# The order of three PE steps in the attention slots of a two-layer hybrid decoder trunk

**Trace summary.** One profiled execution on the slowest core, in us unless ns is written; L12 is line 12 of the kernel. 1 busy time (PEld: TensorE's weight loads), 2 busy tenths in 40 slices (PEclk: granted clock), 3 DMA queues, 4 the chain that ended last, 5 costly groups with the idle time before them and its releaser, 6 DMA issues.

```text
span 1188.1 us, 18386 instructions
## 1 busy us (share of the span) xinstructions
PE 1170.8 (99%) x7523; PEld 1051.2 (88%) x7523; DVE 777.1 (65%) x1174; ACT 572.9 (48%) x811; POOL 60.6 (5%) x93
## 2 busy tenths in 40 slices
PE   8999999999999999999999999999999999999997
PEld 7988899999998888888889888999989988888886
DVE  6877756877545475665578777579675455766565
ACT  5655444545455355444355545453465444544443
POOL 1000002300000000000000000033000000000000
PEclk9999999999999999999999999999999999999999
DMA  7743425655654455655456444355656443665661
GB/s 238 232 142 125 160 81 178 217 164 181 214 175 142 142 177 189 200 178 191 163 153 205 142 143 139 103 173 190 213 177 209 146 142 107 228 197 177 195 207 41
DMA packets 156428, 201.31 MB, mean 169 GB/s; under 512 B 7168, under 2 KB 111928, under 8 KB 156344
## 3 DMA queue, kind: packets, MB, share of 16 engines
q1 hardware_dynamic: 155616, 199.58, 52.2%
q10 hardware_dynamic: 728, 0.55, 0.1%
HBM read 199.04 MB, written 1.08 MB: 168 GB/s over the span
## 4 chain that ended last, share of the span: by engine, by line
PE 83%; DVE 5%; issue 4%; DMA 4%; ACT 3%; POOL 1%; SPq 0%; DVEq 0%; POOLq 0%; ACTq 0%
PE psum L1138 10%; PE psum L1115 10%; PE psum L1140 10%; PE psum L1139 10%; PE psum L1127 9%; PE psum L1128 9%; PE psum L1129 9%; PE psum L1116 5%; ACT w_hi L751 2%; DMA raw<-in_w_br_ssd_dram 2%; PE psum L1322 2%; PE psum L1283 1%; PE psum L1294 1%; DVE w_lo L1468 1%; PE psum L1344 1%
## 5 line engine op out<-in xcount | busy, mean ns | idle before, releaser
L1468 DVE TENSOR_TENSOR w_lo<-raw,w_hi 128x2048 fp32r<-128x2048 f32 (+1 forms) x182 | 408.9, 2250 | 214.8 <-ACT w_hi L751 214.1
L751 ACT ACTIVATE w_hi<-raw 128x2048 fp32r<-128x2048 f32 (+1 forms) x182 | 341.7, 1879 | 151.7 <-PE psum L1140 109.7
L1127 PE MATMUL psum<-act_both,w_hi 128*128 128x256 f32 x832 | 241.0, 290 | 0.0
L1128 PE MATMUL psum<-act_both,w_hi 128*128 128x256 f32 x832 | 235.2, 283 | 0.0
L1129 PE MATMUL psum<-act_both,w_lo 128*128 128x256 f32 x832 | 235.2, 283 | 0.0
L1115 PE MATMUL psum<-act_both,w_hi 128*128 128x512 f32 x512 | 181.8, 399 | 0.0
L1127 PEld LDWEIGHTS psum<-act_both,w_hi 128*128 128x128 f32 x832 | 159.3, 191 | 1.1 <-issue 0.5
L1128 PEld LDWEIGHTS psum<-act_both,w_hi 128*128 128x128 f32 x832 | 159.4, 192 | 0.6 <-issue 0.5
L1129 PEld LDWEIGHTS psum<-act_both,w_lo 128*128 128x128 f32 x832 | 159.2, 191 | 0.0
L1116 PE MATMUL psum<-act_both,w_lo 128*128 128x256 f32 x512 | 143.7, 281 | 0.0
L1115 PEld LDWEIGHTS psum<-act_both,w_hi 128*128 128x128 f32 x512 | 96.1, 188 | 24.3 <-DVE act_both L1497 0.7
(11 more groups left out here) (262 smaller groups left out, 1962.5 us busy)
## 6 DMA issues: line engine op xcount, KB each, us to landing
raw<-in_w_in_dram SPq DMA_DIRECT2D x34, 1024.0 KB, 5.2
raw<-in_w_up_dram SPq DMA_DIRECT2D x32, 1024.0 KB, 5.3
raw<-in_w_down_dram SPq DMA_DIRECT2D x32, 1024.0 KB, 5.0
raw<-in_w_gate_dram SPq DMA_DIRECT2D x24, 1024.0 KB, 7.1
raw<-in_w_ckv_dram SPq DMA_DIRECT2D x16, 1024.0 KB, 5.3
raw<-in_w_br_ssd_dram SPq DMA_DIRECT2D x8, 1024.0 KB, 10.0
raw<-in_w_mix_out_dram SPq DMA_DIRECT2D x8, 1024.0 KB, 5.5
raw<-in_w_cq_dram SPq DMA_DIRECT2D x8, 1024.0 KB, 5.2
```

What stands on the lines that cost most here:

```text
L751: act.activation(w_hi[:, slot, 0:n], raw[:, slot, 0:n], ACT.Copy).then_inc(hi_ready.sem, 1)
L1127: pe.matmul(dst, m_hi[:, k, cs], a_hi[:, k, :], start=k == 0, stop=False)
L1128: pe.matmul(dst, m_hi[:, k, cs], a_lo[:, k, :], start=False, stop=False)
L1468: dve.tensor_tensor(w_lo[:, slot, 0:n], raw[:, slot, 0:n], w_hi[:, slot, 0:n].bitcast(F32), ALU.subtract).then_inc(lo_ready.sem, 1)
```

**Starting point.**

| what | value |
|---|---|
| median of 3 runs | 1189.03 us (1189.0 to 1190.13) |
| the profiled execution | 1189.82 us, span 1188.1 us |
| mean granted clock of PE in it | 0.997 |
| PE, busy | 1170.8 us (99%) |
| DVE, busy | 777.1 us (65%) |
| ACT, busy | 572.9 us (48%) |
| PE's share of the chain that ended last | 83% |

**Task.**

```python
h = rmsnorm(x, norm_mix)
q_a, k_a, v_a, q_b, k_b, v_b, z, xbc, dt_raw = split_cols(h @ w_in, IN_SIZES)
y_a = swa_sink_attention(rope(q_a), rope(k_a), v_a, sinks)   # window 128
y_b = moba_attention(q_b, k_b, v_b)                          # one block of 256: causal
y_c = ssd_mixer(z, xbc, dt_raw, ...)                         # conv over 4 tokens, SiLU, chunked scan
gates = sigmoid(h @ w_gate + b_gate)
x += (g_a * (y_a @ w_br_swa) + g_b * (y_b @ w_br_moba) + g_c * (y_c @ w_br_ssd)) @ w_mix_out
x += cross_attention(rmsnorm(x), rmsnorm(mem))
x += relu(rmsnorm(x) @ w_up) ** 2 @ w_down
```

**Patch.** Within a slot PE's scores move behind its values. Nothing is added or removed, no wait is changed, and no other engine's stream is touched.

```diff
@@ -1393,8 +1393,6 @@
                     h = u - CROSS_SLOT0
                     if u == SWA_T_SLOT:
                         swa_turn(l)
-                    if 0 <= job_at(u) < SSD_JOB0:
-                        job_scores(l, job_at(u))
                     if 0 <= job_at(u - 1) < SSD_JOB0:
                         job_turn(l, job_at(u - 1))
                     for i, (_, branch, c, g) in enumerate(CLOSINGS):
@@ -1407,6 +1405,8 @@
                                       start=True, stop=True).then_inc(full(key), 1)
                     if 0 <= job_at(u - 2):
                         job_values(l, job_at(u - 2))
+                    if 0 <= job_at(u) < SSD_JOB0:
+                        job_scores(l, job_at(u))
                     if u == STATES_SLOT:
                         pe.wait_ge(*xdec_ready.at(l, 1))
                         for g in range(SSD_GROUPS):
```

**Predicted.** PE, busy 99% of the span, was taken as the bound. Per layer 5.0 + 2.0 + 1.3 - 0.5 = 7.8 us, 15.6 for two, on 1189.0 gave 1204.6 us; range 1198.5 to 1209.5.

**After the run.** New time over old: 1.0145, so slower.

| | before | after |
|---|---|---|
| median | 1189.58 us (1189.0 to 1190.48, 4 runs) | 1207.08 us (1205.7 to 1207.86, 4 runs) |
| ratio | | 1.0145, interval 1.013 to 1.016 |
| profiled execution, its span | 1189.82 us, 1188.1 us | 1207.86 us, 1206.1 us |
| mean granted clock of PE in it | 0.997 | 0.994 |

A forecast was written before the change was run, and what follows sets the result against it.

The forecast's parts named there:

- The bare order (1): PE's switches between 128-row and 64-row matmuls in 15 slots a layer: -2.7 to +2.7 us in all, taken as zero.
- the rule weighed in the prediction: PE might load the scores' weights under the values, making the switching sum up to 2.7 us smaller.
- The exps (2): Transposes in slots 9, 11, 15, 18 and 21 wait for ACT's later exp: 5.0 us a layer beyond today's.
- The rigid chain from scores to exp: Scores, DVE's mask, convolution, ACT's tanh, exp in xbc slots: 6.73 us in all; later scores delay exp equally.
- Bank YB (3): Transposes wait for DVE's later reads: 2.0 us more in slot 14, 1.3 in slot 17; slot 23's 0.5 wait goes.
- the second layer as the first: The second layer was taken to lose the same 7.8 us as the first, since its slots recur there.
- The low clock: Rival: PE's clock falls to 1.2 GHz behind new waits, 1.65 us each time, 1207.9 to 1211.2 us; chance 0.16.
- A stretch of 0.50 behind a wait: Sign that the prediction is wrong: PE's granted clock at 0.50, which is 1.2 GHz, behind a wait.
- nothing there should end last: DVE's weights' low parts behind the masks come at most some 2 us later; PE needs them two units on.
- Only the exps count: Rival: DVE's work ahead of two YB reads closes up, those waits vanish, 2 times 5.0 remain: 1199.0 us; chance 0.09.
- No wait stands in the way: Rival: PE starts values and scores while transposes wait, or exp comes earlier: 1189 us, give or take 2.7; chance 0.08.
- faster: Rival: ACT, not DVE, ends the chain to exp in xbc slots, so exp comes earlier: 1184.3 us; chance 0.05.

The follow-up runs named there:

- slots 13 and 16 alone: Kernel before, with scores behind values only in slots 13 and 16, all other slots in the old order: 1193.57 us, ratio 1.0027.
- the filled kernels: Changed kernel with 14 unused matmuls ahead of slot 14's waiting transposes: 1207.26 us; with 11 more in slot 15 too: 1205.95 us.
- the four steps that came late: Kernel before, with the transposes of slots 14, 17, 21 and 23 moved behind the values: 1188.16 us, ratio 0.998.

**Why the prediction was right.**

**The bare order (1)**, taken at zero between -2.7 and +2.7 us, is zero. Seven slots whose waits don't change kept their length within 0.01 us. The -2.7 and +2.7 were the bounds of this term alone, so that the measured 1207.08 lies within them (1201.9 to 1207.3) is luck: what was missing in the forecast came from elsewhere. Slot 12 of after shows values into scores, PE and its weight loads together:

```profile
84.72 0.53 PEld L1322 LDWEIGHTS psum<-v_a,pT_sb 128*128 128x128 f32 x4
84.82 0.56 PE L1322 MATMUL psum<-v_a,pT_sb 128*128 128x64 f32 x4
85.31 0.30 PEld L1283 LDWEIGHTS psum<-qkT_a 64*128 64x128 f32 x4
85.31 0.70 PE L1283 MATMUL psum<-qkT_a 64*128 64x256 f32 x4
```

The switch into 64 rows came with the scores to their new place behind the values, and costs as much there. It didn't become cheaper either: the weights of the values are loaded 0.10 us ahead of them (84.72), but those of the scores only when the scores start (85.31), not under the values. So the rule weighed in the prediction, the pull-ahead of the Trainium skill's "TensorE: Matmul & The Clock Gate" (Part 3, The mechanism), isn't seen between these two steps. The rule is for row groups that don't conflict, or for a load into the background buffer; the values use all 128 rows and the scores 64 of them, so the prediction applied it where its first condition isn't met. The Trainium skill's "TensorEngine Tiling (Array Packing)" (Key Properties) states that a change of tiling mode drains the engine. A slot has two changes in either order, into 64 rows and back, and by that rule the engine drains at each, wherever it stands; the seven slots agree.

**The exps (2)** were forecast at 0.53, 0.74, 1.49, 0.68 and 1.58 us more and came to 0.57, 0.77, 1.51, 0.71 and 1.61 where nothing else disturbed them. The rigid chain from scores to exp (0.19 us later in slot 8, as worked out) and the release 0.05 us behind exp's end both held. That the chain goes through the tanh is shown by the run with exp ahead of it. In the first layer job 7 had no wait: the low clock stretched unit 15 by more than exp was late. Hence nine entries where ten were named.

**Bank YB (3)** was forecast as waits of 2.20 and 1.53 us and came out as 2.17 and 1.36 in the first layer; slot 23 gained 0.67 us where 0.5 was said. The row of work from the mask to the end of the last read took 8.08 us before and after for slot 14, but for slot 17 it shrank from 8.12 to 7.71: DVE got back 0.41 us where the sum has 0.26. The 0.5 of slot 23 is the figure in the list, which counts from the recorded end of a matmul; from the starts that wait was 0.69. The gain there is found in every kernel with the new order in slot 22 and not with slots 13 and 16 alone, as the prediction has it. In the second layer slot 14 grew by 1.81 only. In the first, DVE pauses for 0.35 us behind the first instruction of job 6's mask; in the second it doesn't, so the read came early enough before, without a wait, and "the second layer as the first" is wrong by 0.2 us. The run with slots 13 and 16 alone shows that these waits start with the masks of those two slots.

**The sum.** Without the low clock the slots give 7.8 us for the first layer (with the 2.05 of the filled kernels in slot 14 and 1.5 in slot 15) and 7.6 for the second, so 15.4 where the forecast said 15.6. Two things were left out of it and make up the miss:

- The low clock. It was a rival with a chance of 0.16 and a price of 1.65 us a place, not part of the forecast. In the profiled execution it occurred once: 6.7 us at half the clock lose 3.35, the wait of slot 15 (1.5) vanishes in that, and the first layer is 1.7 us over the sum without it. That this is near the 1.65 is luck: the stretch was twice as long as the one that the price was taken from, and half of its loss was hidden. The argument against it, that dense units stand on both sides of the wait, didn't hold. A stretch of 0.50 behind a wait was named as a sign that the prediction is wrong, and it is there: the outcome is the forecast's chains plus one fall of the rival, and the 1207.08 lies nearer to the rival's 1207.9 than to 1204.6.
- Some 1.2 us behind the slots (0.58, 0.43 and 0.15). The prediction said that nothing there should end last, but PE did wait longer there. The scan's closing (L1335) already waited for DVE before, and this wait was taken as fixed. Over the kernels run here its total lies between 1.9 and 3.0 us, for edits that hardly differ in what feeds it, so whether the new order lengthens it is open.

**Other cases.** "Only the exps count" failed at DVE's gaps: the rows of work behind the masks closed up by 0.41 us in slot 16 and not at all in slot 13. "No wait stands in the way" and "faster" both failed at the place they named. In slot 14 of after the values start at 102.47, behind the waiting transposes, though they had been ready. And DVE, not ACT, still starts the chain to the tanh, which waits 3.04 us for it.

**What to carry to other kernels.**

In an in-order stream a step that waits should not stand ahead of one that starts the next long chain, nor ahead of one that is ready: the order of three small steps was worth 17.5 us here, although none of them took longer. To price such a move, find in the timeline how early each result is there before it is asked for, and follow both ends: how much later the chain starts and how much earlier its result is wanted. That two orders do the same work on the engine that bounds the kernel doesn't show that they cost the same. Moving only the four steps that came late was worth more than either of the two other orders tried in all slots, though little in all.

**What the hardware showed.**

The clock fell behind waits inside a dense program. In after, PE waited 2.2 us in slot 14, and from 102.8 to 109.5 us the granted clock was 0.50 (1.2 GHz). In the kernel with exp ahead of the tanh it fell in the second layer's slot 14 and not in the first's, with the like waits. Its stretches, second layer and first:

```profile
689.80:693.20 3.40, 3.40 (x10) 2.27 (x11) 1.99 (x10) 2.39 (x4) 0.00 (x0) 0.51 0.66 255
100.00:106.00 6.00, 5.44 (x31) 4.50 (x32) 3.38 (x13) 3.59 (x7) 0.00 (x0) 1.00 0.53 175
```

With the wait of slot 14 filled, it fell behind slot 15's; with both filled, behind slot 21's. Each fall of 3.4 us cost about 1.5 us in its slot. In the profiled executions, to fill one wait with matmuls held the clock there, and another wait had the fall; the medians gained nothing clear of noise. Each kernel has one trace, so that the fill moved the fall is likely but not shown.

The opening's low clock isn't the same from one kernel to the next, though no edit touches it: 0.50 or so for 3.4 us in before and after the earlier trace rows, not at all in the profiled execution with the transposes last, and for 6.8 us in the one with scores first in seven slots. The stretches, of the former and then of the latter:

```profile
10.60:13.90 3.30, 3.25 (x16) 2.37 (x17) 3.30 (x10) 3.30 (x10) 0.00 (x0) 1.00 1.08 368
```

```profile
10.60:13.90 3.30, 2.69 (x6) 2.04 (x7) 3.30 (x8) 3.30 (x8) 0.00 (x0) 0.50 1.08 374
14.00:17.30 3.30, 3.30 (x12) 2.64 (x11) 2.81 (x9) 2.11 (x6) 0.00 (x0) 0.51 0.60 127
```

At half the clock, 3.4 us more or less are some 1.7 us in a single execution; two of the kernels above differ from before by only 0.8 and 1.1.
